# VectorE's order of "add the result" and "split the weights ahead" in output projections and third branches

## The edit

In the third branch of each layer, and in the three output projections, VectorE's call of `ahead(split_lo, ...)` moves from before the handling of a block's result to behind the add. The last of each projection goes to the end of the stage. No operation is added or removed.

```diff
--- before.py
+++ after.py
@@ -1181,7 +1181,8 @@
 
                 for br in range(0, 3):
                     for s in range(SLOTS):
-                        ahead(split_lo, dve, G + 15 + br, s)
+                        if br < 2:
+                            ahead(split_lo, dve, G + 15 + br, s)
                         if (br, s) == (0, 0):
                             attended(5)
                         ks = slice(2 * s, 2 * s + 2)
@@ -1199,17 +1200,20 @@
                         if br == 2:
                             nc.vector.drain()
                             nc.vector.tensor_tensor(merged[:, ks, :], merged[:, ks, :], part, ALU.add).then_inc(merged_ready, 1)
+                            ahead(split_lo, dve, G + 15 + br, s)
                             if s:
                                 merged_lo(s - 1)
                 merged_lo(SLOTS - 1)
                 for n in range(KT):
-                    ahead(split_lo, dve, G + 18 + n // SLOTS, n % SLOTS)
                     dve.wait_ge(blk_done, SLOTS + 4 * (G + 18) + n + 1)
                     nc.vector.tensor_tensor(xS[:, n, :], stream_ps[n % SLOTS][:, 0:S], xS[:, n, :], ALU.add).then_inc(dve_evac, 1)
+                    if n < KT - 1:
+                        ahead(split_lo, dve, G + 18 + n // SLOTS, n % SLOTS)
                     if l < LAYERS - 1 and n:
                         scale_split_lo(dve, l + 1, n - 1)
                 if l < LAYERS - 1:
                     scale_split_lo(dve, l + 1, KT - 1)
+                ahead(split_lo, dve, G + 19, SLOTS - 1)
 
             dve.wait_ge(rstd_ready, 1 + LAYERS)
             for half in range(2):
@@ -1471,10 +1475,12 @@
             dve.wait_ge(x_back, 16)
             for w in range(0, 2):
                 for s in range(SLOTS):
-                    ahead(split_lo, dve, G_WO + w, s)
                     dve.wait_ge(blk_done, SLOTS + 4 * (G_WO + w) + s + 1)
                     xt = xS[:, bass.ds(4 * w + s, 1), :].rearrange("p a n -> p (a n)")
                     nc.vector.tensor_tensor(xt, stream_ps[s][:, 0:S], xt, ALU.add).then_inc(dve_evac, 1)
+                    if 4 * w + s < KT - 1:
+                        ahead(split_lo, dve, G_WO + w, s)
+            ahead(split_lo, dve, G_WO + 1, SLOTS - 1)
             split_norm(2 + LAYERS, G_NORM2, 2 * LAYERS + 2, oS, xS, hS_hi, hS_lo)
             for w in range(0, FT // 2):
                 for s in range(SLOTS):
```

## What the kernel has to compute

```
# first block, for each of two layers
merged = (g[:, :, 0] * (y_pool @ w_branch[l, 0])
          + g[:, :, 1] * (y_attn @ w_branch[l, 1])
          + g[:, :, 2] * (y_mem @ w_branch[l, 2]))
x = x + merged @ w_out[l]
# second block, one layer
merged = jax.nn.sigmoid(gate_a) * y_a + jax.nn.sigmoid(gate_b) * y_b
h_res = h_res + merged @ w_out[l]
h2 = rmsnorm(h_res, norm2_w[l])
```

## Where the time went without the edit

| | us |
|---|---|
| median of 3 runs | 1331.68 (1330.61 to 1386.72) |
| profiled execution | 1332.94, span 1331.1 |
| TensorE busy | 1240.6 (93%) |
| VectorE busy | 855.9 (64%) |
| ScalarE busy | 630.3 (47%) |
| `w_lo` on VectorE, 342 times | 1.258 each |
| `w_hi` on ScalarE, 342 times | 1.052 each |

### Profiler output for the unedited kernel

The page is one execution under the profiler, slowest core; times in us unless marked ns, Lnnn a source line. Parts: engine busy times, 40 slices in busy tenths (PEclk is TensorE's granted clock), DMA queues, the critical chain, the costliest instruction groups (busy, mean ns, idle before and its releaser), DMA issues.

```text
span 1331.1 us, 26909 instructions
## 1 busy us (share of the span) xinstructions
PE 1240.6 (93%) x11228; PEld 1198.6 (90%) x11228; DVE 855.9 (64%) x1369; ACT 630.3 (47%) x1014; POOL 217.7 (16%) x237
## 2 busy tenths in 40 slices
PE   5999999998899999998799899999998997999997
PEld 5898999998899989987699899999997897999997
DVE  4754756666568566664488686876876565555544
ACT  6544555543645455534477733233333635444443
POOL 3100140001100510031000162542732000000000
PEclk9998999998999999999899999999999998999999
DMA  6554554454555644454254332323223553565653
GB/s 247 187 174 138 168 167 153 135 159 125 185 173 160 189 143 127 140 162 156 95 168 154 116 98 94 109 76 105 89 87 112 169 181 121 165 187 184 195 195 111
DMA packets 59912, 196.34 MB, mean 147 GB/s; under 512 B 6382, under 2 KB 14088, under 8 KB 59664
## 3 DMA queue, kind: packets, MB, share of 16 engines
q1 hardware_dynamic: 49248, 179.33, 42.9%
q10 hardware_dynamic: 10016, 12.90, 2.8%
q0 software_dynamic: 528, 2.40, 0.7%
HBM read 190.37 MB, written 4.23 MB: 146 GB/s over the span
## 4 chain that ended last, share of the span: by engine, by line
PE 76%; DVE 9%; ACT 7%; issue 4%; DVEq 2%; POOLq 1%; DMA 0%; ACTq 0%; POOL 0%
PE stream_ps L287 16%; PE stream_ps L288 16%; PE stream_ps L302 12%; PE stream_ps L281 4%; ACT w_hi L267 3%; DVE w_lo L273 3%; PE stream_ps L283 3%; PE stream_ps L282 3%; PE free_ps L1840 2%; PE free_ps L1852 2%; PE stream_ps L1924 2%; PE stream_ps L338 1%; PE stream_ps L343 1%; PE stream_ps L339 1%; PE stream_ps L1682 1%
## 5 line engine op out<-in xcount | busy, mean ns | idle before, releaser
L273 DVE TENSOR_TENSOR w_lo<-raw,w_hi 128x1024 fp32r<-128x1024 f32 x342 | 427.4, 1258 | 262.0 <-ACT w_hi L267 260.0
L287 PE MATMUL stream_ps<-h_hi,w_hi 128*128 128x256 f32 (+1 forms) x1504 | 381.6, 290 | 25.1 <-DVE h_lo L1226 14.4
L267 ACT ACTIVATE w_hi<-raw 128x1024 fp32r<-128x1024 f32 x342 | 356.5, 1052 | 51.8 <-PE stream_ps L1682 26.2
L288 PE MATMUL stream_ps<-h_lo,w_hi 128*128 128x256 f32 (+1 forms) x1504 | 374.9, 286 | 0.0
L287 PEld LDWEIGHTS stream_ps<-h_hi,w_hi 128*128 128x128 f32 x1504 | 289.7, 193 | 33.0 <-issue 22.4
L288 PEld LDWEIGHTS stream_ps<-h_lo,w_hi 128*128 128x128 f32 x1504 | 290.1, 193 | 0.2
L302 PE MATMUL stream_ps<-h_hi,w_lo 128*128 128x256 f32 (+1 forms) x1424 | 199.5, 282 | 3.0 <-DVE w_lo L273 3.0
L302 PEld LDWEIGHTS stream_ps<-h_hi,w_lo 128*128 128x128 f32 x1424 | 182.6, 189 | 3.4 <-DVE w_lo L273 3.4
L281 PE MATMUL stream_ps<-h_hi,w_hi 128*128 128x256 f32 (+1 forms) x384 | 116.5, 303 | 2.1 <-DVE w_lo L273 2.1
L283 PE MATMUL stream_ps<-h_hi,w_lo 128*128 128x256 f32 (+1 forms) x384 | 108.5, 283 | 0.0
L282 PE MATMUL stream_ps<-h_lo,w_hi 128*128 128x256 f32 (+1 forms) x384 | 108.4, 282 | 0.0
(11 more groups left out here) (352 smaller groups left out, 2187.3 us busy)
## 6 DMA issues: line engine op xcount, KB each, us to landing
raw<-stream_dram SPq DMA_DIRECT2D x342, 512.0 KB, 3.6
gate_spill<-gate_out ACTq DMA_DIRECT2D x16, 128.0 KB, 2.5
decay<-gate_spill POOLq DMA_DIRECT2D x2, 640.0 KB, 7.8
xT<-xT_dram ACTq DMA_DIRECT2D x4, 272.0 KB, 7.9
wik<-wik_dram ACTq DMA_DIRECT2D x2, 544.0 KB, 5.1
mem_raw<-memT_dram ACTq DMA_DIRECT2D x2, 512.0 KB, 9.3
hankel<-rel_scratch POOLq DMA_DIRECT2D x1, 1024.0 KB, 8.7
x_spill<-xT ACTq DMA_DIRECT2D x1, 1024.0 KB, 4.8
```

The costliest lines, as they stand in the source:

```text
L267: nc.scalar.activation(w_hi[s][:, :, :], raw[:, s, :].rearrange("p (k n) -> p k n", k=KT), ACT.Copy).then_inc(hi_ready, 1)
L273: nc.vector.tensor_tensor(w_lo[s][:, :, :], raw[:, s, :].rearrange("p (k n) -> p k n", k=KT), w_hi[s][:, :, :].bitcast(F32), ALU.subtract) ...
L287: nc.tensor.matmul(ps, l_hi, r_hi, start=first, stop=False)
L288: nc.tensor.matmul(ps, l_hi, r_lo, start=False, stop=False)
```

## A guess before measuring

In the touched projections the loop between adds, not TensorE, was taken as the limit, with TensorE setting the pace once it was cut. Projections 14 us plus third branches 6.5 made 20.5, so 1331.7 becomes 1311 us, range 1305.5 to 1319.

## Measured

Run time went down by 1.3%.

The median fell from 1331.14 us to 1313.53 us, by 17.6 us; the ratio is 0.9873, with a 95% interval of 0.9849 to 0.9896 (a gain of 14 to 20 us). One of the four executions of each kernel was far slower than the rest (1386.72 us before, 4170.95 us after the change); the ratio leaves these two out. The profiled execution took 1313.76 us with a span of 1310.9 us, against 1332.94 us and 1331.1 us.

The account below looks back on a forecast made before the run.

Parts of the forecast that it names:

- The loop sets layer 0's pace at 3.39 us, TensorE needs 2.84, and cutting it gives 6.6 us there.: Layer 0's output projection: last add near 345.6 instead of 352.2 us, the next head following directly, a gain of 6.6 us.
- In layer 1 and in the second block the last add comes 3.7 us earlier, and so does the norm behind it.: Their output projections: first to last add falls from 20.96 to about 17.3 us, 3.7 us each, because norms wait for it.
- The third branches give 2.5 us per layer, and perhaps 1 us more from TensorE's clock.: Each layer's third branch: net 2.5 us, perhaps 1 us more from a shorter half-clock time; 6 to 7 us in two layers.
- The three spacings: Third branches: the gaps between adds, 4.25 us before, were to shrink by 0.9 us each.
- The way from the last sum to the projection's first add: End of each third branch: a low half now stands before the last two merged halves, put at 0.2 us longer.
- VectorE's work per block: Third branches: about 3.3 us, from low half 1.23, product 0.78, add 0.61 and low half of merged 0.65.
- The deferred low half might come too late for TensorE (1360 us).: TensorE waits 1.65 us in every block, costing 29 us, near 1360 us; 2% chance for slower by over 2%.

## Afterwards

### Why the prediction was right, and which term of it was off

The forecast was 1311 us, 20.5 us less than before, in a range of 1305.5 to 1319 us; measured were 1313.53 us and 17.6 us. **The main cause of the gain: in the three output projections, a loop through VectorE and ScalarE held back the adds, and with them TensorE (in layer 0) or the norm (in the other two).** The loop was: VectorE adds a result, ScalarE copies or squares that row, ScalarE makes the high half of the block three ahead, VectorE makes its low half, and only then comes VectorE's next add. With the projections alone in the new order the kernel took 1319.96 us against 1331.94, 12.0 of the 17.6 us. With VectorE's order left as it was and the loop opened on ScalarE instead, by taking each row behind the next high half, it took 1319.82 us. This second kernel shows that the loop was the cause, and not VectorE's order as such.

Step by step:

- *The loop sets layer 0's pace at 3.39 us, TensorE needs 2.84, and cutting it gives 6.6 us there.* Right. After the change successive blocks are 2.84 us apart, and the next head's first scaled result came 25.64 us after the first add instead of 32.41: 6.77 us. Only 1.6 us of this lay inside the projection, where TensorE's last block ended 17.2 us after the first add instead of 18.8. Most of the rest lay at the start of the next head. Before the change TensorE waited there for a high half that the loop had delivered late (timeline, in brackets the idle time before):

```profile
347.68 0.39 PE L287 MATMUL stream_ps<-u_hi,w_hi 128*128 128x256 f32 x1 [0.30 <-ACT w_hi L267]
...
351.06 0.58 PE L287 MATMUL stream_ps<-u_hi,w_hi 128*128 128x256 f32 x1 [2.88 <-ACT w_hi L267]
```

  It then went on at half its clock for some 3 us, with 0.21 us from product to product instead of 0.12. After the change it had no such wait, and the granted clock was 1.00. The forecast went by the last add alone (6.5 us earlier after the first one) and did not name this slower clock.
- *In layer 1 and in the second block the last add comes 3.7 us earlier, and so does the norm behind it.* The first half was right: first to last add took 17.25 and 17.44 us instead of 20.96. The second half is the term that was mis-sized: the norms gained only 2.43 and 2.25 us. TensorE's eight sums of squares (L379, 3.47 us for sixteen operations) had for the most part run in idle time: seven of them while TensorE waited for the late last add and its square, the eighth beside ScalarE's table load. Once the add was no longer late, all eight stood on the path, right behind the last block. TensorE's sums in layer 1 before the change, and its wait for the last square:

```profile
619.22 3.18 PE L379 MATMUL free_ps<-wide,cst 128*128 128x256 f32 x14
623.99 0.70 PE L379 MATMUL free_ps<-wide,cst 128*128 128x256 f32 x2 [1.60 <-ACT wide L725]
```

  and after it, all in a row and with no wait:

```profile
602.98 1.11 PE L302 MATMUL stream_ps<-h_hi,w_lo 128*128 128x256 f32 x8
603.92 3.62 PE L379 MATMUL free_ps<-wide,cst 128*128 128x256 f32 x16
```

  With six of the eight sums left out, the distance from the first add to the norm fell by a further 1.26 and 1.25 us: that is where the missing 1.3 us of each norm went. The six sums take 2.6 us, but no more than this was to be had, as the logarithm waits next for its table load, 1.28 us in the trace. The Trainium skill, in "ScalarE: Activation LUTs", section "What ACT_TABLE_LOAD costs", gives about 1283 ns for it; the trace agrees. In these two projections TensorE itself had never been held back: in layer 1 its last block ended 17.1 us after the first add both before the change (619.22 - 602.12) and after it (603.92 - 586.87), in the second block 17.3 and 17.2 us, at a granted clock of 1.00. All that could be gained there was the lag of the last add behind TensorE.
- *The third branches give 2.5 us per layer, and perhaps 1 us more from TensorE's clock.* Right in size: 2.55 us against the old order where the clock cost it nothing (17.95 us from the branch's first sum to the projection's first add, now 15.40), 4.33 and 3.80 us against the profiled execution of the kernel before, where the clock did cost it time. In the old order each sum stood behind a low half, for which VectorE sat idle for 1.05 us and more until ScalarE had the high half; in the new order no such wait is left. That the 2.5 us came out so exactly is in part luck, as two errors cancelled. The three spacings were to shrink by 0.9 us each, 2.7 us together; they shrank by 3.7 us (12.76 us from first to last sum, now 9.08). The way from the last sum to the projection's first add, put at 0.2 us longer, grew by 1.1 us (5.2 to 6.3). VectorE's work per block was put at 3.3 us; the sums now stand 3.12 us apart, and the first two 2.84, which is TensorE's pace. With the branches alone in the new order the kernel took 1326.99 us against 1331.94.
- *The deferred low half might come too late for TensorE (1360 us).* It didn't. In layer 0's projection TensorE is busy for the whole 17.2 us from the first add to the end of the last block.

Put together from the distances, the change is worth 11.45 + 2 x 2.55 = 16.6 us against branches that lost nothing to the clock, and 19.6 us against the profiled execution, where both lost time to it. The measured 17.6 us lies between. The forecast was 2.9 us too large, and the two norms fell short by about as much, 2.7 us (7.4 forecast, 4.68 measured). What is left is smaller than the differences between executions: the unchanged stretch ahead of layer 0's third branch alone took 307.6 to 310.7 us in the seven traces.

### What to carry to other kernels

When an engine does "prepare ahead, then take the result" and another does "take the result, then prepare ahead", look for the loop that the two orders close between them: its length, not either engine's busy time, is the pace, and one of the orders is enough to open it. Count what such a wait had been hiding: work that another engine did in its idle time (here TensorE's sums of squares) stands on the path as soon as the wait is gone, so a gain at the last add is not yet a gain at what follows. And judge a stretch by several executions of the unchanged code before putting a size on it: here the old order in the third branch took 17.96 us in one execution and 19.71 in another.

### What the runs showed that was not expected

TensorE's clock after one and the same wait differed from execution to execution. In the third branch's old order TensorE sits idle for 3.01 us behind the first products of the projection, waiting for a high half. There are eight stretches with that order, two in each of four executions (the kernel before, and three of the others). In five of them the clock fell to half around the end of that wait: in all four of layer 0 and in one of layer 1. In two of the five it was back before it cost anything, as TensorE had to wait for a low half of `merged` in any case: mean granted clock 0.90 and 0.91, 17.96 and 17.99 us. In three it stayed down longer: 0.82 or 0.83, 19.20 to 19.71 us. The other three stretches ran at 1.00, 17.94 and 17.95 us. Why layer 0 fares worse is open. At the lower of its two levels, 1.2 GHz, two products of TensorE in a row take 0.42 to 0.43 us from start to start, at 2.4 GHz 0.24 us. TensorE's timeline in layer 0 before the change (in brackets the idle time before):

```profile
319.59 0.39 PE L287 MATMUL stream_ps<-h_hi,w_hi 128*128 128x256 f32 x1 [3.01 <-ACT w_hi L267]
...
322.83 0.58 PE L287 MATMUL stream_ps<-h_hi,w_hi 128*128 128x256 f32 x1 [0.57 <-DVE h_lo L1179]
```

and after it:

```profile
316.93 0.39 PE L287 MATMUL stream_ps<-h_hi,w_hi 128*128 128x256 f32 x1 [0.20 <-ACT w_hi L267]
...
320.17 0.38 PE L287 MATMUL stream_ps<-h_hi,w_hi 128*128 128x256 f32 x1 [1.57 <-DVE h_lo L1179]
```

With waits of 0.20 and some 1.57 us the clock stayed at 1.00 in all six stretches with the new order. The Trainium skill, in "TensorE: Matmul & The Clock Gate", section "What's actually happening", says that the number of slow products before the clock first rises varies from run to run of one kernel. Here something alike is seen in mid-kernel, behind a wait: 1.00 in three of eight stretches, and less in five. It moves this kernel by up to 1.8 us per branch, 3 us in both, a sixth of what the change gives.
